# Residual by accumulating transfers into the output staging rows, issued from GpSimd, for all blocks but the last

## The chip, the cores and the metric

One Trainium2 chip, all 8 of its cores. Each core runs the same program on 2 of the 16 sequences, and no core talks to another. The metric is the device time of the slowest core, in microseconds. The engines are TensorE (PE: matmuls, weight loads as PEld), VectorE (DVE), ScalarE (ACT), GpSimd (POOL) and SyncE (SP), which only issues transfers. Each engine works through its own list of instructions strictly in order and waits on semaphores; 16 DMA engines carry the transfers of all queues.

## The reference, cut to what matters

One layer on x of 16 x 2048 x 1024 (float32):

```python
shift, scale, gate = jnp.split(jax.nn.silu(c) @ w_ada + b_ada, 3, axis=-1)
h = rms_norm(x, norm_g) * (1.0 + scale[:, None, :]) + shift[:, None, :]
z = h @ w_in                    # 1024 -> 3072: lru_x | lru_gate | q | k | v | attn_gate
...
y_lru = rg_lru(causal_depthwise_conv(xl), ...) * silu(gl)     # 512 channels
y_att = moba_attention(rms_norm(q), rms_norm(k), v) * silu(ga)  # 8 heads of 64
y = jnp.concatenate([y_lru, y_att], axis=-1) @ w_out
return x + gate[:, None, :] * y
```

The attention is over blocks of 256 positions: each query sees its own block causally and the three past blocks with the highest q . mean(k). The LRU group is a linear recurrence along the sequence. The change is about the last line, `x + gate * y`.

## The kernel before, in words

A core has 2 x 2048 rows. They are worked in 8 stages n of 512 rows (4 tiles u of 128) for the input side, and in 16 blocks B of 256 rows for attention and output. Weights stay on chip in bf16 (WI, WO), loaded from GpSimd's queue at the start.

**Input side.** For each tile SyncE loads x ("xd", line 935), ScalarE squares and sums it, GpSimd makes the reciprocal root, VectorE scales it to HN ("xn", L663). From stage 2 on SyncE transposes HN by DMA into HT ("ht", L950); before that TensorE does. VectorE applies scale and shift ("mo", L679). Then TensorE multiplies by WI: q, k, v, the gates and the LRU input ("zq", "zk", "zv", "zg", "zx", "zl"; L396, L419).

**Attention.** A unit H is a pair of heads of one block (H // 4 is the block), and a group g one pair of blocks of keys. Per group TensorE forms the scores ("qk", L485, L491), ScalarE the exponential (L621, L617 for the block's own), GpSimd masks the block's own ("tri", L900), TensorE multiplies by v ("pv", L512). VectorE normalises the unit ("fin", L845, L848), GpSimd multiplies by the gate to Y ("fy", L910), SyncE transposes Y by DMA into YA ("yd", L956).

**Output.** "ou" (B, x), x from 0 to 3, is a half of 512 columns of one tile a = x // 2 of 128 rows: eight matmuls of 512 columns against WO into one PSUM bank (L525; four with YL, four with YA). VectorE multiplies the bank by the gate into the staging buffer OT (L856), then adds OT to the half of slot X[:, 1 + a] that holds the rows of x (L859), in place. These rows were loaded again by SyncE ("rl", L968), after the previous block's store from the same slot had landed. SyncE stores the slot when both halves are done ("st", L961). OT is one buffer, also used by the choice of blocks ("sel"), so each multiplication first waits for the previous reader of OT.

All TensorE results other than the scores and OB go through three PSUM banks W in turn: a step's bank must have been read by ScalarE and VectorE three steps later (`gw`).

**The order.** What each engine does is one written-out string per engine (PE_ORDER and so on). Each letter names a row of `rows()`, and takes its next entry. Nothing is decided at run time, and an engine that waits holds up all that is behind it in its string. On GpSimd "wg" loads the gate's columns of w_ada and "wo" w_out; its string has the powers "ss" and "rx" for the norms of q and k, the masks, "fy" and the squares "a2". Slots X[:, 0] to X[:, 2] first serve stages 0 and 1 of the input side; later stages load into X[:, 0] alone, and 1 and 2 are the staging rows.

## Time and profile before

| | before |
|---|---|
| median of 3 runs (range) | 805.62 us (804.53 to 806.29) |
| the profiled execution, its own time | 808.02 us |
| its span on the slowest core (7) | 805.5 us |
| spans of the 8 cores | 795.8 to 805.5 us |
| mean granted clock of the cores | 0.982 (core 7) to 0.996 |
| TensorE busy | 730.4 us, 91% |
| VectorE busy | 534.4 us, 66% |
| ScalarE busy | 554.2 us, 69% |
| GpSimd busy | 355.5 us, 44% |
| transfers from SyncE's queue | 62.07 MB, 29.0% of 16 engines |
| transfers from GpSimd's queue | 15.21 MB, 12.8% |

All rows are of core 7. The difference between the time and the span lies outside the first and last instruction. The mean granted clock is relative to 2.4 GHz. Busy time of an engine says what it did, not what it held up: for that each wait has to be read where it stands.

### The profile page before, as it was taken

The numbers are of one execution on the slowest core, as the hardware profiler recorded it, in microseconds if no ns is written. First come the engines' busy times: TensorE is split into PE (matmuls) and PEld (weight loads), VectorE is DVE, ScalarE is ACT, GpSimd is POOL, SyncE is SP. The second block draws the span as 40 slices with busy tenths as digits, with TensorE's granted clock in tenths as the row PEclk, the third lists the DMA queues.
The fourth block names the chain that finished last, engine by engine and source line by source line (L and its number), as shares of the span: only waits on it lengthen the run. The fifth ranks groups of instructions, "written<-read, shape, count | busy, mean of one in ns | idle before, by whom it ended". The sixth has DMA issues, their size and how long they took to land.

```text
span 805.5 us, 20121 instructions; the slowest of 8 cores (795.8 to 805.5 us)
## 1 busy us (share of the span) xinstructions
PE 730.4 (91%) x6656; PEld 379.5 (47%) x6656; DVE 534.4 (66%) x1137; ACT 554.2 (69%) x733; POOL 355.5 (44%) x352
## 2 busy tenths in 40 slices
PE   0277998999999999999999999999999999999985
PEld 0233444445555455545555545445554455555442
DVE  1135787887876879656377778778776678663244
ACT  2122668568868688878989675677686488978870
POOL 7117328626752455311434577635742364313110
PEclk9999899999999999999999999999999999999998
DMA  8999984161247033260321543564114120130223
GB/s 175 177 186 163 170 141 125 53 156 31 90 113 181 16 75 70 76 161 12 109 51 44 127 124 93 129 147 124 36 44 113 59 61 31 47 96 6 63 88 135
DMA packets 68171, 78.55 MB, mean 98 GB/s; under 512 B 45924, under 2 KB 52196, under 8 KB 68072
## 3 DMA queue, kind: packets, MB, share of 16 engines
q1 hardware_dynamic: 58184, 62.07, 29.0%
q0 software_dynamic: 9888, 15.21, 12.8%
q8 instruction: 56, 0.92, 0.5%
q14 instruction: 43, 0.35, 0.2%
HBM read 65.19 MB, written 16.79 MB: 102 GB/s over the span
## 4 chain that ended last, share of the span: by engine, by line
PE 74%; DMA 7%; DVE 5%; ACT 4%; issue 4%; POOL 2%; SPq 2%; DVEq 0%; POOLq 0%; ACTq 0%
PE W L396 25%; PE W L525 13%; PE W L419 9%; PE S L485 8%; PE OB L512 8%; DMA KV<-w_ada 4%; PE S L491 4%; ACT PT L621 3%; DMA HT<-HN 2%; PE W L430 2%; PE W L443 2%; PE W L438 1%; SPq L956 1%; PE W L409 1%; POOL RSC L888 1%
## 5 line engine op out<-in xcount | busy, mean ns | idle before, releaser
L621 ACT ACTIVATE PT<-S 128x1024 bf16<-128x1024 f32 x224 | 222.8, 1023 | 43.0 <-PE S L491 22.5
L396 PE MATMUL W<-HT,WI 128*128 128x512 bf16 x1024 | 245.8, 385 | 4.6 <-DVE GA L740 1.8
L900 POOL TENSOR_TENSOR PT<-PT,CB 128x512 bf16<-128x512 bf16 x64 | 80.3, 1256 | 200.1 <-ACT PT L617 200.1
L888 POOL TENSOR_TENSOR RSC<-SM 128x8 bf16<-128x8 f32 x64 | 116.3, 1818 | 101.7 <-DVE SM L690 92.5
L396 PEld LDWEIGHTS W<-HT,WI 128*128 128x128 bf16 x1024 | 95.0, 99 | 108.7 <-issue 21.3
L512 PEld LDWEIGHTS OB<-KV,PT 128*128 128x128 bf16 x2176 | 91.6, 98 | 59.7 <-issue 37.1
L419 PE MATMUL W<-WI,HT 128*128 128x512 bf16 x480 | 115.2, 385 | 2.0 <-DVE HT L679 2.0
L512 PE MATMUL OB<-KV,PT 128*128 128x65 bf16 x2176 | 111.9, 194 | 4.5 <-POOL PT L900 2.3
L485 PE MATMUL S<-QR,KV 64*128 64x256 bf16 (+1 forms) x1152 | 102.8, 268 | 4.3 <-ACT PT L621 4.3
L525 PE MATMUL W<-WO,YL 128*128 128x512 bf16 x256 | 66.8, 384 | 4.8 <-DMA YA<-Y 4.5
L685 DVE COPY TMP<-W 128x512 f32<-128x512 f32 x64 | 44.0, 689 | 39.8 <-ACT SQ L552 39.2
L419 PEld LDWEIGHTS W<-WI,HT 128*128 128x128 bf16 x480 | 44.4, 98 | 50.4 <-issue 7.3
L491 PE MATMUL S<-UNST,CB 64*128 64x512 bf16 x352 | 67.4, 378 | 0.0
L552 ACT ACTIVATE SQ<-W 128x512 bf16<-128x512 f32 x64 | 38.3, 598 | 41.3 <-PE W L396 32.4
L525 PE MATMUL W<-WO,YA 128*128 128x512 bf16 x256 | 66.6, 383 | 0.0
L485 PEld LDWEIGHTS S<-QR,KV 64*128 64x128 bf16 x1152 | 42.1, 94 | 48.3 <-issue 32.3
L856 DVE TENSOR_TENSOR OT<-W,GATE 128x512 f32<-128x512 f32 x64 | 44.0, 688 | 30.3 <-PE W L525 29.2
L910 POOL TENSOR_TENSOR Y<-FO,GA 128x256 bf16<-128x256 f32 x64 | 46.7, 732 | 31.5 <-DVE FO L848 30.7
L565 ACT ACTIVATE TMP<-W 128x512 f32<-128x512 f32 x64 | 38.4, 600 | 29.9 <-PE W L419 15.9
L617 ACT ACTIVATE PT<-S 128x768 bf16<-128x768 f32 x64 | 51.9, 812 | 7.6 <-PE OB L512 4.5
L859 DVE TENSOR_TENSOR X<-OT,X 128x512 f32<-128x512 f32 x64 | 45.7, 714 | 9.2 <-DVE OT L856 5.7
L560 ACT ACTIVATE KV<-W 128x512 bf16<-128x512 f32 x32 | 19.1, 601 | 42.6 <-PE W L409 27.9
(114 smaller groups left out, 1011.4 us busy)
## 6 DMA issues: line engine op xcount, KB each, us to landing
X<-x SPq DMA_DIRECT2D x63, 512.0 KB, 4.6
out<-X SPq DMA_DIRECT2D x32, 512.0 KB, 3.1
WI<-w_in POOLq DMA_DIRECT2D x5, 1024.0 KB, 55.3
KV<-w_ada POOLq DMA_DIRECT2D x8, 512.0 KB, 23.3
KV<-w_ada POOLq DMA_DIRECT2D x2, 1024.0 KB, 54.0
WO<-w_out POOLq DMA_DIRECT2D x1, 2048.0 KB, 17.4
WI<-w_in POOLq DMA_DIRECT2D x8, 128.0 KB, 33.4
YA<-Y SPq DMA_TRANSPOSE x64, 3.3
```

The source lines that it names most:

```text
L396: o = e.matmul(wb(st)[:, :], WI[:, kt, ft * 128:(ft + 1) * 128], HT[:, n % 2, kt, :], start=(kt == 0), stop=(kt == 7))
L419: o = e.matmul(wb(st)[:, :], HT[:, n % 2, kt, i * 128:(i + 1) * 128], WI[:, kt, c * 512:(c + 1) * 512], start=(kt == 0), stop=(kt == 7))
L485: o = e.matmul(S[g % 2][:, hl * 512 + c0:hl * 512 + c0 + 256 - q0], kk[r, :], q[r, q0:256], start=(slot == 0), stop=(slot == 1 and not mas ...
L491: o = e.matmul(S[g % 2][:, hl * 512:(hl + 1) * 512], bcast(CB[r:r + 64, c:c + 1], [[0, 128]]), bcast(UNST[r:r + 64, B % 2, :], [[0, 2], [1 ...
L512: o = e.matmul(OB[:, (qt * 2 + hl) * 65:(qt * 2 + hl + 1) * 65], PT[:, g % 2, c0:c0 + 128], VR[:, t, (hp * 2 + hl) * 65:(hp * 2 + hl + 1) ...
L525: o = e.matmul(wb(st)[:, :], lhs, WO[:, kt, nh * 512:(nh + 1) * 512], start=(kt == 0), stop=(kt == 7))
L617: e.activation(PT[:, g % 2, :].rearrange("p (a n) -> p a n", a=2)[:, :, 0:384], S[g % 2][:, :].rearrange("p (a n) -> p a n", a=2)[:, :, 0: ...
L621: e.activation(PT[:, g % 2, :], S[g % 2][:, :], AF.Exp).then_inc(a_ex.sem, a_ex.tick(g))
L859: e.tensor_tensor(xr, OT[:], xr, ALU.add).then_inc(d_ot.sem, d_ot.tick((B, i)))
L888: e.tensor_tensor(RSC[:, c:c + 8], sm(S_SSQS + c, S_SSQS + c + 8), bcast(sm(S_NHALF), [[0, 8]]), ALU.pow).then_inc(g_rsc.sem, g_rsc.tick(( ...
L900: e.tensor_tensor(p, p, bcast(TRI, [[0, 2], [0, 2], [1, 128]]), ALU.mult).then_inc(g_tri.sem, g_tri.tick(H))
L910: e.tensor_tensor(Y[:, hp, :, :], FO[:, H % 2, :].rearrange("p (q d) -> p q d", q=2), GA[:, (B % 2) * 2:(B % 2) * 2 + 2, hp * 128:(hp + 1) ...
```

## The change

- "rl" for blocks 0 to 14 moves from SyncE's string to GpSimd's, behind both products of its tile, and becomes an accumulating transfer: the DMA adds the rows of x to what the slot holds.
- For these blocks VectorE multiplies straight into the slot. It waits for the previous block's store from that slot (block 0: for the last reader of the slot in stage 1), and makes no addition. OT isn't used.
- The store waits for the accumulation.
- Block 15 keeps the old way (load, multiply into OT, add), but in other places: tile 0 in X[:, 0], tile 1 in the bytes of HN. SyncE loads them as soon as the last input tile has left these.
- All five strings are written anew. 592 of TensorE's 1067 entries keep their place, and most others move by one to three. At the end ou(14,1) goes from place 1046 to 1058, ou(14,2) from 1059 to 1061, behind the last pv. VectorE's last normalisation, behind ou(14,2) before, is now ahead of ou(14,0). On GpSimd "wg" moves from behind the four reciprocal roots of stage 0 to behind the second mask, "wo" behind two more of these roots. On SyncE the last steps are now: transposes 58 to 61, store (13,0), store (13,1), transposes 62 and 63, load (15,1), stores (14,0), (14,1), (15,0), (15,1).

```diff
@@ rows()
-            [("fy", 0, H) for H in range(64)], row("a2")]
+            [("fy", 0, H) for H in range(64)], row("a2"), [("rl", B, a) for B in range(15) for a in range(2)]]
...
-          [("rl", B, a) for B in range(16) for a in range(2)], [("gl", 0, x) for x in range(4)]]
+          [("rl", 15, a) for a in range(2)], [("gl", 0, x) for x in range(4)]]
@@ build_program()
+    def resid(B, a):
+
+        if B < 15:
+            return X[:, 1 + a, :]
+        return HN[:].rearrange("p a n -> p (a n)").bitcast(F32) if a else X[:, 0, :]
...
+    ld_r = [sig("ld_r%d" % i, 16) for i in range(2)]
@@ dve()
-                xr = X[:, 1 + a, nh * 512:(nh + 1) * 512]
-                w.wait_ge(p_w, m)
-                w.wait_ge(*ot_read)
+                xr = resid(B, a)[:, nh * 512:(nh + 1) * 512]
+                w.wait_ge(p_w, m)
                 w.wait_ge(ld_gate, 2 if B >= 8 else 1)
-                e.tensor_tensor(OT[:], wb(st)[:, :], GATE[:, nh * 512:(nh + 1) * 512], ALU.mult).then_inc(d_w.sem, d_w.tick(m))
-                w.wait_ge(d_w, m)
-                w.wait_ge(ld_x[1 + a], ("r", B, a))
-                e.tensor_tensor(xr, OT[:], xr, ALU.add).then_inc(d_ot.sem, d_ot.tick((B, i)))
-                ot_read = (d_ot, (B, i))
+                if B < 15:
+                    if B:
+                        w.wait_ge(st_out[a], B - 1)
+                    else:
+                        w.wait_ge(d_hn, (1, 1 + a))
+                    e.tensor_tensor(xr, wb(st)[:, :], GATE[:, nh * 512:(nh + 1) * 512], ALU.mult).then_inc(d_w.sem, d_w.tick(m))
+                else:
+                    w.wait_ge(*ot_read)
+                    e.tensor_tensor(OT[:], wb(st)[:, :], GATE[:, nh * 512:(nh + 1) * 512], ALU.mult).then_inc(d_w.sem, d_w.tick(m))
+                    w.wait_ge(d_w, m)
+                    w.wait_ge(ld_x[1 + a], ("r", B, a))
+                    e.tensor_tensor(xr, OT[:], xr, ALU.add).then_inc(d_ot.sem, d_ot.tick((B, i)))
+                    ot_read = (d_ot, (B, i))
@@ pool()
+            elif k == "rl":
+                J = n * 2 + i
+                w.wait_ge(d_w, wn("ou", n, i * 2))
+                w.wait_ge(d_w, wn("ou", n, i * 2 + 1))
+                e.dma_start(out=resid(n, i), in_=x_d[J * 128:(J + 1) * 128, :], accum_op=ALU.add) \
+                    .then_inc(ld_r[i].sem, ld_r[i].tick(n))
@@ sp()
-                w.wait_ge(d_ot, (n, i * 2 + 1))
-                e.dma_start(out=out_d[J * 128:(J + 1) * 128, :], in_=X[:, 1 + i, :]).then_inc(st_out[i].sem, st_out[i].tick(n))
+                if n < 15:
+                    w.wait_ge(ld_r[i], n)
+                else:
+                    w.wait_ge(d_ot, (n, i * 2 + 1))
+                e.dma_start(out=out_d[J * 128:(J + 1) * 128, :], in_=resid(n, i)).then_inc(st_out[i].sem, st_out[i].tick(n))
...
-                if n:
-                    w.wait_ge(st_out[i], n - 1)
-                else:
-                    w.wait_ge(d_hn, (1, 1 + i))
-                e.dma_start(out=X[:, 1 + i, :], in_=x_d[J * 128:(J + 1) * 128, :]) \
+                w.wait_ge(d_hn, (7, 3))
+                if i:
+                    w.wait_ge(ld_h[2], (7, 2))
+                    w.wait_ge(ld_h[3], (7, 3))
+                e.dma_start(out=resid(n, i), in_=x_d[J * 128:(J + 1) * 128, :]) \
```

## Rows read from the trace of the kernel before

**Rows 1.** Busy time by stretch: start:end, length, busy (x instructions), clock, DMA, GB/s.
```profile
core 7: us, PE busy (x) PEld busy (x) DVE busy (x) ACT busy (x) POOL busy (x), PEclk, DMA share, GB/s
0.00:100.00 100.00, 54.85 (x422) 28.07 (x422) 39.45 (x98) 30.69 (x50) 44.52 (x58) 0.97 1.04 173
100.00:700.00 600.00, 584.65 (x5244) 303.83 (x5243) 447.19 (x946) 452.60 (x604) 293.55 (x276) 0.99 0.35 88
700.00:789.00 89.00, 81.93 (x962) 44.09 (x960) 40.81 (x84) 70.87 (x81) 16.95 (x19) 1.00 0.25 73
789.00:806.00 17.00, 9.00 (x34) 3.49 (x32) 6.92 (x10) 0.00 (x0) 0.53 (x1) 0.82 0.36 127
```

**Rows 2.** Waits of SyncE's queue: for whom, us in total, times, longest.
```profile
SPq L67 <- DMA out<-X: 29.4, 13, 5.2
```

**Rows 3.** Timeline of TensorE: start, us, operation; in brackets idle time before, releaser.
```profile
120.60 1.89 PE L396 MATMUL W<-HT,WI 128*128 128x512 bf16 x8 [1.69 <-ACT XL L573]
...
263.71 3.23 PE L396 MATMUL W<-HT,WI 128*128 128x512 bf16 x8 [1.78 <-DVE GA L740]
...
354.69 1.02 PE L525 MATMUL W<-WO,YL 128*128 128x512 bf16 x4 [1.66 <-DMA YA<-Y]
...
625.25 2.96 PE L419 MATMUL W<-WI,HT 128*128 128x512 bf16 x8 [1.95 <-DVE HT L679]
```

**Rows 4.** The end: timeline, then chain of waits, then one stretch.
```profile
776.68 1.94 ACT L621 ACTIVATE PT<-S 128x1024 bf16<-128x1024 f32 x2 [2.20 <-PE OB L512]
...
787.17 0.35 PE L512 MATMUL OB<-KV,PT 128*128 128x65 bf16 x6 [0.68 <-POOL PT L900]
787.27 0.69 DVE L859 TENSOR_TENSOR X<-OT,X 128x512 f32<-128x512 f32 x1 [0.17 <-DVE OT L856]
...
792.09 1.02 PE L525 MATMUL W<-WO,YL 128*128 128x512 bf16 x4 [2.85 <-DMA YA<-Y]
...
784.51 1.74 PE W L525 x8
...
792.09 8.77 PE W L525 x32
...
792.00:796.00 4.00, 3.91 (x12) 1.57 (x13) 1.00 (x2) 0.00 (x0) 0.00 (x0) 0.65 0.58 168
```

**Rows 5.** VectorE: one group of lines, then timeline of blocks 4 and 5.
```profile
L859 DVE TENSOR_TENSOR X<-OT,X 128x512 f32<-128x512 f32 x64 | 45.7, 714 | 9.2 <-DVE OT L856 5.7 <-DMA X<-x 0.2
...
354.57 0.69 DVE L859 TENSOR_TENSOR X<-OT,X 128x512 f32<-128x512 f32 x1
...
368.32 0.68 DVE L856 TENSOR_TENSOR OT<-W,GATE 128x512 f32<-128x512 f32 x1
```

**Rows 6.** Timeline of SyncE's queue around 350 us.
```profile
349.53 0.52 SPq L968 DMA_DIRECT2D X<-x  x1
350.14 1.16 SPq L956 DMA_TRANSPOSE YA<-Y  x1
```

**Rows 7.** GpSimd's issue of a transfer of 128 rows, group of lines: busy, mean ns.
```profile
L866 POOL DMA_DIRECT2D KV<-w_ada x8 | 4.5, 592 | 0.9 <-POOLq L160 0.9
```

**Rows 8.** Transfers of the page: count, KB each, median us from issue to landing.
```profile
X<-x SPq DMA_DIRECT2D x63, 512.0 KB, 4.6
out<-X SPq DMA_DIRECT2D x32, 512.0 KB, 3.1
...
WO<-w_out POOLq DMA_DIRECT2D x1, 2048.0 KB, 17.4
```

**Rows 9.** GpSimd's loads by line (ns; first and last start; landing), second mask.
```profile
L872 POOL DMA_DIRECT2D WI<-w_in x5: 1027/1036/1067, 10.2 to 14.7; - x5
...
DMA to landing us min/median/max: 40.0/55.3/68.5
...
L917 POOL DMA_DIRECT2D KV<-w_ada x2: 760/777/794, 39.1 to 39.8; - x2
...
DMA to landing us min/median/max: 50.9/54.0/57.1
...
81.62 1.15 POOL L900 TENSOR_TENSOR PT<-PT,CB 128x512 bf16<-128x512 bf16 x1 [1.60 <-ACT PT L617]
```

59 lines of the change are left out of this document (30 added, 29 removed).

## The prediction

> **What bounds the kernel now.** I read the busy time by stretches first, then the waits, then the timeline at the places where TensorE is idle. TensorE works 584.7 of the 600 us between 100 and 700 us, against 447 on VectorE, 453 on ScalarE and 294 on GpSimd [rows 1]. The change takes no work from TensorE, so it can win only where TensorE is idle: 45.2 us before 100 us, 15.3 in the long middle, 7.1 from 700 to 789, and 8 in the last 17, of which about 4.6 lie behind its last matmul. The first 100 us are a load phase (DMA engines full, 173 GB/s) that the change leaves alone but for a little. Behind 200 us three idle times are over 1.6 us: 1.78, 1.66 and 1.95 [rows 3]. All end chains of SyncE's: a transposing transfer came late, and VectorE or TensorE waited for it. Two are followed by matmuls at the lower granted clock: eight take 3.23 and 2.96 us where the eight at 120.60 take 1.89, which loses 2.4 us more. From 700 us on most waits are for ScalarE's exponentials. The end is a chain of its own [rows 4]: the last pv matmuls (787.17 to 787.52), the normalisation, GpSimd's product, the transpose of Y, then 2.85 us idle until 792.09. The clock falls here too: its mean is 0.65 from 792 to 796, so most of that time is at the lower of the two levels (1.2 and 2.4 GHz), and the 32 matmuls behind the idle time take 8.77 us where four groups at 1.74 would take 7.0.
>
> **The change, part by part.** The sum is made against the profiled execution's own 808.02 us (span 805.5); the median of the runs shown, 805.62, is 2.4 lower and takes the same difference.
>
> *VectorE.* 60 of 64 additions go: 60 x 0.714 = 42.8 us [rows 5]. The multiplication stays, with another destination. VectorE is busy 75% of the middle and TensorE 97%, so nearly all of this lies beside TensorE's work. What it can shorten is the rest of the middle's 15.3 us, 9.9 when the three above are set aside, in many small pieces with several engines behind them. I take -0.5; the ends are 0 and -3, if shorter backlogs also bring masks and normalisations forward.
>
> *SyncE.* 30 reloads leave its queue, and with them the waits for the previous store (29.4 us, thirteen times [rows 2]). SyncE works strictly in order, and this is on the path: the reload at 349.53 (0.52 us) stands right ahead of the transpose at 350.14 for which TensorE idles 1.66 us [rows 6]. The bytes don't go, only the place in the queue, and the transposes still take their time. The three idle times with their clock falls are 5.4 + 2.4 = 7.8 us. I take a third, -2.5: at each place one issue of half a microsecond, and one clock fall spared; the ends are 0 and -6.
>
> *GpSimd.* 30 accumulating issues are added; no such transfer is in the trace. The nearest plain ones, 128 rows each, cost the engine 0.59 us [rows 7], those with 1024 rows 1.04 [rows 9]: 30 x 0.6 = 18 us, at most 31, on an engine that is idle half the time. Each waits for two products of VectorE, and behind it on the queue stand the masks (for pv), the powers and copies for the norms of q and k, and the products Y. I take +1; the ends are 0 and +5 (30 issues with a sixth of a microsecond on the path each).
>
> *A longer way to the slot's next use.* Before: add, store, reload, add. After: both multiplications, GpSimd's issue, the accumulation (landing time L), SyncE's store, then the next block's multiplication into the same slot, which holds a PSUM bank until then. A plain load lands in 4.6 us, a store in 3.1; below, L is bounded by 4.6, above by 17.4, the 2 MB load on GpSimd's queue [rows 8]. The accumulation must read its destination too, so I take load and store together, 7.7 us. The tightest place: the last value of a slot of block 4 is ready at 354.57 + 0.69, block 5's product for it starts at 368.32, 13.1 us later [rows 5]. GpSimd's wait and issue 1.3, L 7.7, SyncE's issue 0.5 and the store 3.1 are 12.6: it fits by half a microsecond, and most blocks have more time. But SyncE now stands at stores with transposes behind them. +1 (0 to +5; more only in the slow rival).
>
> *The start.* Loading the gate's columns of w_ada moves from 39 us to behind the second mask, which ran at 81.6. What is ahead of it in that queue lands 68.5 us after an issue at 14.7, so its bytes could not flow before 83 anyway; it lands at about 97 either way [rows 9]. 0 (-1 to +2).
>
> *The end.* ou(14,1) moves from ahead of the last unit's matmuls to between them, ou(14,2) behind the last pv, so two output groups (3.5 us) and not one lie under the chain to Y's transpose; on VectorE the last normalisation moves ahead of all of block 14's products, where it stood behind an addition (787.27 to 787.96). The chain from the last pv, 4.57 us, becomes 4.4, and 0.9 us of it stay uncovered, not 2.85. The last pv is not a whole group (1.74) earlier: ScalarE's pieces set the pace there. It stands idle 2.20 us ahead of 776.68 [rows 4], for pv matmuls behind the output group that now goes elsewhere, so the bounds are 0 and 1.74. I take 0.5. The last block starts 0.7 us earlier, and an idle time of 0.9 should keep the clock up: another 8.77 - 7.0 = 1.8. Together -2.5. Against it: block 14's last accumulation. Its product is ready 4.4 us after the last pv, it is issued at 5.3 and lands at 13.0, and its store stands ahead of block 15's, whose last would be ready at 13 too. Three stores then go at once: +1.5. In all -1 (ends -3 and +1).
>
> Sum: -0.5 - 2.5 + 1 + 1 + 0 - 1 = -2.0; the profiled execution comes to 806.0 and the median to 803.6.
>
> A rule bears on the stores' terms. The row shows a plain load of 512 KB at 4.6 us [rows 8]. The Trainium skill, "Collectives: The Full Stack" (The bandwidth ceiling), says that a sum in the DMA path costs throughput not for the adding but because it reads two sources, by about a factor of two. No row here shows it; as an estimate by that page L would be 9.2, 1 us over the tightest place and 1.5 more at the end, and the sum about +0.5.
>
> **The rivals.**
> *Slow accumulation (slower).* L is three plain loads, 14 us. The tightest place is then short by 14 + 4.9 - 13.1 = 5.8 us, of which TensorE's other two PSUM banks hide some 3, and the places with less slack than 19 us add 1 to 2: +5. At the end block 14's last store can't issue before 5.3 + 14 = 19.3 us after the last pv, 6.3 later than with L = 7.7. So -2 + 5 + 6.3 = +9.3, 815. It decides from L = 9 at the end and from 8.2 at the tightest place. For it: the destination is read as well, and a GpSimd transfer took 17.4 us. Against: that one had four times the bytes, and the middle uses a third of the DMA engines.
> *GpSimd's queue.* A wait for a late product holds masks and norms. 30 issues of 1 us, a tenth on the path, and five waits of 0.5: +5.5, and the other terms -3: 808. For: each issue waits in order for two products. Against: half the engine is free.
> *No change.* The idle times come up elsewhere in the new orders: 805.6. For: TensorE is bound by its own work, and its 7.1 us from 700 to 789 are not VectorE's. Against: the 2.85 us at the end have a known cause.
> *All SyncE chains close.* -6 there, -2.5 at the end, +1 on GpSimd: 798. For: each of the three places is SyncE's. Against: the bytes stay.
> *That it doesn't do what it says* would show as 64 additions left; nothing speaks for it.
>
> **Chances.** Forecast, with its own range 800 to 805: 0.42; all chains closed 0.12; no change 0.18; GpSimd's queue 0.11; slow accumulation 0.17. A measurement of this kernel tells about 0.2%, 1.6 us, from no change; a fifth of the forecast's case lies within it as does a little of GpSimd's. Faster 0.48, within 0.22, slower 0.30. The range 797 to 811 leaves out some 5 in a hundred below and 12 above.
>
> **What would show it.** VectorE's busy time falls by 43 us to about 491, with 4 additions left; GpSimd's rises by 18 to 30. Accumulations land in 7 to 9 us; over 10 the slow rival holds, and VectorE's products then wait for stores. SyncE's waits for stores vanish and waits for accumulations come. The idle time ahead of the last block is about 1 us, at full clock behind it, and the last three stores go within 1 us of each other. If the middle's idle time is still 15 us, SyncE's term was wrong; if new waits behind accumulations sum to over 5 us, the prediction falls.

## The result and the profile after

The changed kernel takes 824.17 us (median; 823.26 to 828.92) against 805.08 us for the kernel before, timed beside it: a ratio of 1.0255, 95% interval 1.0224 to 1.0286. It is slower by 2.5%, and the forecast, 803.6 with a range up to 811, missed it. The profiled execution took 823.26 us with a span of 821.6.

The page of the kernel after, its slowest core (core 7): busy time, one group of lines, three kinds of transfers.

```profile
PE 732.6 (89%) x6656; PEld 380.9 (46%) x6656; DVE 494.0 (60%) x1077; ACT 552.4 (67%) x733; POOL 372.1 (45%) x382
...
L868 DVE TENSOR_TENSOR X<-W,GATE 128x512 f32<-128x512 f32 x60 | 41.0, 687 | 44.6 <-PE W L533 42.6
...
X<-x SPq DMA_DIRECT2D x32, 512.0 KB, 4.6
out<-X SPq DMA_DIRECT2D x31, 512.0 KB, 3.2
X<-x POOLq DMA_DIRECT2D x30, 512.0 KB, 6.0
```

The change does what it says: VectorE has 494 us of work left, 60 products and 4 additions where there were 64 of each [rows 5], and 30 transfers moved to GpSimd's queue. They land in 6.0 us (median), faster than the 7.7 taken. So VectorE's work went as forecast, and the slow accumulation that the forecast feared did not come.

The stretches of [rows 1] from 100 us on, the last two with other borders:

```profile
core 7: us, PE busy (x) PEld busy (x) DVE busy (x) ACT busy (x) POOL busy (x), PEclk, DMA share, GB/s
...
100.00:700.00 600.00, 574.01 (x5104) 298.07 (x5104) 407.30 (x877) 439.37 (x589) 301.40 (x295) 0.98 0.40 86
700.00:806.00 106.00, 96.91 (x1110) 51.50 (x1105) 43.03 (x99) 83.43 (x97) 26.41 (x30) 1.00 0.26 62
806.00:822.00 16.00, 7.83 (x36) 3.21 (x34) 6.22 (x9) 0.00 (x0) 1.69 (x2) 0.90 0.83 234
```

TensorE stands idle for 26 us of the middle instead of 15.3, although VectorE has 40 us less to do there. SyncE stands at a store until its rows are complete. Its waits at stores on core 7, first in before (for VectorE's additions), then in after (for accumulations):

```profile
SPq L67 <- DVE X L859: 167.3, 21, 29.8
```

```profile
SPq L67 <- DMA X<-x: 133.1, 20, 27.6
```

So SyncE waited at stores in before too, and in total longer (beside the 29.4 us at reloads [rows 2]). Nor is it new that something ready is queued behind such a wait: on core 7 of before the input of Y's unit 53 was ready at 687.0, and its transpose was issued at 699.5, behind a store that waited until 699.0. It cost nothing, because TensorE's next output group came at 714.9. What counts is whether the transfer behind the store comes later than TensorE needs it. In after one does. The chain of waits of core 0 from 515 to 540 us (start, us, what; small steps left out), TensorE at its end, and three lines of the timeline: VectorE's last product for the store's rows, GpSimd's accumulation, and Y's unit 39:

```profile
518.95 5.38 DMA X<-x
...
524.40 0.34 SPq L985
...
524.83 1.42 SPq L971
...
526.34 2.01 SPq L977
...
529.73 0.53 SPq L985
...
530.31 1.61 SPq L956
...
532.01 4.58 DMA YA<-Y
...
536.72 3.56 PE W L533 x8
...
536.72 1.86 PE L533 MATMUL W<-WO,YL 128*128 128x512 bf16 x4 [3.19 <-DMA YA<-Y]
...
509.55 0.69 DVE L868 TENSOR_TENSOR X<-W,GATE 128x512 f32<-128x512 f32 x1 [0.49 <-PE W L533]
...
518.95 0.92 POOL L932 DMA_DIRECT2D X<-x  x1
...
522.13 0.98 POOL L925 TENSOR_TENSOR Y<-FO,GA 128x256 bf16<-128x256 f32 x1
```

Read it from the end. TensorE idles 3.19 us for the transpose of Y's unit 39, and the eight matmuls behind the idle time run at the lower granted clock (3.56 us, where 1.9 is usual). That transpose was issued at 532.01, but its input, the product on GpSimd, had been ready since 523.1. Ahead of it on SyncE stood the first store of block 8 (L985, released at 524.4), then a transpose of HN, two of Y, the second store and a load of x, which had piled up behind that store. All eight cores show this idle time, 2.4 to 4.5 us long; before has none over 1.2 us there.

The store was late by two delays, not one. VectorE's last product for its rows ended at 510.2. GpSimd came to the accumulation 8.7 us later, in its own order, and the accumulation took 5.38 us. Over all 30 accumulations the first delay has a median of 7.3 us, on every core; the landing has 6.0.

To see where the time goes on all cores, I took from the timeline of VectorE the starts of its output products (the first of a block, and the last of all) and the difference to the same product of before, core by core. The table gives the medians of the eight differences, in us, for this kernel and those of the experiments. Single cores scatter by up to 9.5 us at block 0 between kernels with the same orders. The medians of e13 and e17, which are the same kernel, lie 1.4 to 3.8 us apart in one column, but their losses from block 6 to block 11 only 1.2 us; so read differences between columns, to about 1.5 us, rather than a column. Each row is one profiled execution: e13's was its fastest (806.96 us, the others up to 816.76), e5's its slowest, e17's its median. The last column is the time from the last product to the end of the span (before: 4.5).

| kernel | block 0 | block 6 | block 11 | last product | product to end |
|---|---|---|---|---|---|
| after | 5.4 | 1.9 | 11.8 | 12.8 | 6.8 |
| e1 plain copy | 3.9 | 0.0 | 4.6 | 4.7 | 5.3 |
| e2 8 columns | 4.2 | 0.6 | 2.0 | 1.3 | 4.5 |
| e3 weight loads early | 4.4 | 2.1 | 12.9 | 12.2 | 6.9 |
| e4 old way, new orders | 4.0 | 9.7 | 20.1 | 27.1 | 4.5 |
| e5 new way, old compute orders | 2.1 | 4.4 | 5.7 | 10.1 | 4.5 |
| e7 SyncE by readiness | 3.9 | 2.4 | 10.6 | 10.7 | 6.8 |
| e13 the same, x first | 2.3 | 0.0 | 0.6 | 0.2 | 7.1 |
| e17 the same again | 4.5 | 1.4 | 3.2 | 4.0 | 6.9 |
| e16 x first, 8 columns | 5.7 | 1.2 | 1.1 | 1.6 | 4.5 |

After loses 5 us before block 0's first product, wins 3.5 back by block 6, loses 10 between blocks 6 and 11, and 2.3 behind the last product.

Another place is near 470 us: all cores of before idle 1.0 to 1.5 us there, four of after 1.0 to 1.7, three 2.3 to 3.9, and core 7, the slowest, 7.39. Its chain of waits around 461 us, and TensorE's wait that it led to:

```profile
460.58 15.24 DMA HT<-HN
...
479.44 0.59 PE L438 MATMUL W<-CB,RSXH 128*128 128x128 bf16 x4 [7.39 <-DVE GA L748]
```

A transpose of HN took 15.24 us. An accumulation was issued 0.9 us behind it from the other queue, took 14.3 us itself, and landed at the same moment. On no core of before did a transpose of HN take over 8.3.

### The profile page after: what moved, and what is told of

It reads as the page before. It is cut to its first block, busy times and chain, and to the rows that moved or that the text cites. A ratio compares the mean times of both kernels' runs of the same rounds, so it can differ in the third digit from the quotient of the medians.

```text
span 821.6 us, 19953 instructions; the slowest of 8 cores (802.9 to 821.6 us)
## 1 busy us (share of the span) xinstructions
PE 732.6 (89%) x6656; PEld 380.9 (46%) x6656; DVE 494.0 (60%) x1077; ACT 552.4 (67%) x733; POOL 372.1 (45%) x382
## 4 chain that ended last, share of the span: by engine, by line
PE 63%; DMA 13%; ACT 6%; issue 6%; DVE 5%; POOL 4%; SPq 1%; ACTq 0%; DVEq 0%; POOLq 0%
PE W L404 20%; PE W L533 11%; PE W L427 8%; PE OB L520 7%; PE S L493 7%; DMA KV<-w_ada 6%; DMA X<-x 4%; PE S L499 4%; ACT PT L629 3%; DMA HT<-HN 2%; PE W L438 1%; PE W L451 1%; PE W L417 1%; POOL RSC L903 1%; PE W L446 1%
## 5 line engine op out<-in xcount | busy, mean ns | idle before, releaser
L629 ACT ACTIVATE PT<-S 128x1024 bf16<-128x1024 f32 x224 | 223.2, 1024 | 44.4 <-PE OB L520 20.1
L915 POOL TENSOR_TENSOR PT<-PT,CB 128x512 bf16<-128x512 bf16 x64 | 77.2, 1206 | 227.6 <-ACT PT L625 218.4
L903 POOL TENSOR_TENSOR RSC<-SM 128x8 bf16<-128x8 f32 x64 | 114.6, 1802 | 80.8 <-DVE SM L698 78.5
L427 PE MATMUL W<-WI,HT 128*128 128x512 bf16 x480 | 114.8, 384 | 0.8 <-DVE KV L716 0.4
L625 ACT ACTIVATE PT<-S 128x768 bf16<-128x768 f32 x64 | 51.8, 810 | 25.5 <-PE OB L520 15.8
L427 PEld LDWEIGHTS W<-WI,HT 128*128 128x128 bf16 x480 | 45.0, 99 | 50.9 <-issue 6.2
L868 DVE TENSOR_TENSOR X<-W,GATE 128x512 f32<-128x512 f32 x60 | 41.0, 687 | 44.6 <-PE W L533 42.6
L573 ACT ACTIVATE TMP<-W 128x512 f32<-128x512 f32 x64 | 38.2, 600 | 29.4 <-PE W L404 16.6
L925 POOL TENSOR_TENSOR Y<-FO,GA 128x256 bf16<-128x256 f32 x64 | 49.1, 768 | 18.1 <-DVE FO L856 17.5
L919 POOL TENSOR_TENSOR LR<-LR 128x512 f32<-128x512 f32 x32 | 35.2, 1101 | 37.0 <-ACT LR L605 37.0
L908 POOL COPY RSXH<-RSC 128x512 bf16<-128x512 bf16 x64 | 46.4, 742 | 7.3 <-POOL RSC L903 6.2
## 6 DMA issues: line engine op xcount, KB each, us to landing
KV<-w_ada POOLq DMA_DIRECT2D x2, 1024.0 KB, 13.9
```

Of the source, the lines that this page charges most:

```text
L427: o = e.matmul(wb(st)[:, :], HT[:, n % 2, kt, i * 128:(i + 1) * 128], WI[:, kt, c * 512:(c + 1) * 512], start=(kt == 0), stop=(kt == 7))
L625: e.activation(PT[:, g % 2, :].rearrange("p (a n) -> p a n", a=2)[:, :, 0:384], S[g % 2][:, :].rearrange("p (a n) -> p a n", a=2)[:, :, 0: ...
L629: e.activation(PT[:, g % 2, :], S[g % 2][:, :], AF.Exp).then_inc(a_ex.sem, a_ex.tick(g))
L903: e.tensor_tensor(RSC[:, c:c + 8], sm(S_SSQS + c, S_SSQS + c + 8), bcast(sm(S_NHALF), [[0, 8]]), ALU.pow).then_inc(g_rsc.sem, g_rsc.tick(( ...
L908: e.tensor_copy(RSXH[:, i % 2, :].rearrange("p (a d) -> p a d", d=64), bcast(RSC[:, i * 8:i * 8 + 8], [[1, 8], [0, 64]])).then_inc(g_rs.se ...
L915: e.tensor_tensor(p, p, bcast(TRI, [[0, 2], [0, 2], [1, 128]]), ALU.mult).then_inc(g_tri.sem, g_tri.tick(H))
```

## The experiments

The ratios are against before, timed beside it on the same chip.

**What the transfers cost: e1 and e2.** The accumulation becomes a plain copy, or shrinks to 8 of the 1024 columns.

```diff
-e.dma_start(out=resid(n, i), in_=x_d[J * 128:(J + 1) * 128, :], accum_op=ALU.add)
+e.dma_start(out=resid(n, i), in_=x_d[J * 128:(J + 1) * 128, :])                                   # e1
+e.dma_start(out=resid(n, i)[:, 0:8], in_=x_d[J * 128:(J + 1) * 128, 0:8], accum_op=ALU.add)       # e2
```

> The changed kernel with one thing undone: the 30 transfers from GpSimd's queue copy x into the slot instead of adding it (so the output is x alone in blocks 0 to 14). Same queue, same bytes written, same orders and waits. The kernel before is at 805, the changed one at 824. Theory A1 (the accumulation itself is what disturbs: it reads its destination too, and transposes in flight beside it are stretched, 15.2 us for one of HT and 12.5 us for one of Y): the longest transposes fall back to about 8 us, the 7.4 us idle time before TensorE's 479 us goes, time 812 to 816. Theory A2 (any transfer from a second queue that runs between the transposes does it): landing times of transposes stay up to 12 to 15 us, time 821 to 825. Theory B (the new orders): 821 to 825.

> The changed kernel with the 30 accumulating transfers cut to 8 columns of 1024 (so x is added in 8 columns only): the issues on GpSimd, all waits and all orders stay, the bytes go. Theory A (the bytes of these transfers beside the transposes, whether for the sum or for the queue): no transposes over 8 us, the idle times at 479 and 554 us shrink, time 811 to 815; what is left above 805 is the start. Theory B (the orders): 820 to 825, with idle times where they are. GpSimd's issues as such (0.92 us each) would show in both e1 and this one as no gain.

Measured: e1 813.38 us, ratio 1.0138 (1.0113 to 1.0163); e2 806.86, 1.0061 (1.0037 to 1.0085). Landing times fall from 6.0 us to 4.1 and to 2.3. e1 lies in the time that theory A1 gave, but not all of that theory's signs came: one transpose of Y near 113 us still takes 14.0 us and one of HN 10.2, and near 470 us TensorE still idles up to 3.9 us. e2 gained more than any of its theories gave. So 75% of the loss hangs on how long the transfers last and what they move. These two can't say by which way: a longer transfer delays transposes beside it, and it also holds SyncE longer at the store.

**The start: e3.** The loads of w_ada's gate columns and of w_out go back to their earlier places on GpSimd's queue (ahead of step ss(0,4) and of xl(1,2)).

```diff
+    move(pool, ("wg", 0, 0), ("ss", 0, 4))
+    move(pool, ("wo", 0, 0), ("xl", 1, 2))
```

> The changed kernel with two loads of weights back in their old places on GpSimd: the gate's columns of w_ada right behind stage 0's reciprocal roots (39 us), w_out ahead of stage 1's third root (101 us and not 109.6). Theory B1 (w_out, now issued 2.2 us before the load of x at 111.8, delays that load to 122, and TensorE idles 3.8 us and then runs at the lower clock): the idle time at 124 us falls to 1 to 2 us on the slow cores and the clock holds, 4 to 7 us gained, 817 to 820. Theory A (all of it lies in the transfers of the middle): no change, 823 to 825.

Measured: 821.13 us, 1.0238 (1.0209 to 1.0267). It lies between the two theories' ranges, and beside the 1.0255 it is no difference that can be told.

**The old way in the new orders: e4.** SyncE loads the residual right behind each slot's store and VectorE adds, in all 16 blocks; the compute orders stay the new ones.

```diff
+    for st in [q for q in pool + sp if q[0] == "rl"]:
+        (pool if st in pool else sp).remove(st)
+        k, n, i = st
+        sp.insert(sp.index(("st", n - 1, i)) + 1 if n else sp.index(("yd", 0, 4)), st)
```

> The new orders with the old way of the residual for all 16 blocks: loads from SyncE's queue, each right behind the store of the slot it reuses, multiplication into OT, addition. Theory A (transfers from GpSimd's queue disturb): time 806 to 812, the landing times of transposes below 9 us. Theory B (the orders themselves are worse on the chip): 818 to 825; the new orders count on 43 us less of VectorE, so some 3 us of this may be VectorE's. SyncE waits behind each store for about 3 us here, which both theories share.

Measured: 832.41 us, 1.0378 (1.0347 to 1.0409), the slowest of all, and outside both theories. SyncE waits 95.9 us for stores there (31 times; 29.4 us in before). The reload behind a store holds the queue for the store's 3 us, everywhere. My placing of the reloads did that, so e4 prices a blocked queue, not the orders.

**The new way in the old compute orders: e5.** Orders of before on TensorE, ScalarE and VectorE; the accumulations put into GpSimd's old order.

> The new way of adding x (accumulating transfers from GpSimd's queue) with the orders of before on TensorE, ScalarE and VectorE. GpSimd has the order of before with the 30 accumulations put in where the products were ready in the trace of before; SyncE's stores stand where the accumulation should have landed, behind the transposes that are ready by then. Theory 'the new orders cost it': the compute orders of before are restored, so most of the loss goes: 0.998 to 1.006 times before (800 to 807 us). Theory 'the transfers cost it' (an accumulation in flight delays the transposes beside it, whatever the order): most of the loss stays: 1.013 to 1.022 (812 to 819 us), with transposes of HN or Y that land later than 9 us.

Measured: 818.73 us, 1.0204 (1.0168 to 1.0241). I took this for "the transfers cost it" at first. Its trace shows otherwise. The chain of waits of core 1 (first two rows) and TensorE's row:

```profile
486.11 1.22 SPq L971
487.38 8.95 DMA X<-x
...
498.78 1.44 PE L427 MATMUL W<-WI,HT 128*128 128x512 bf16 x3 [3.35 <-DVE X L868]
```

The load of x for the next tile was issued behind a transpose of HN that became ready at the same moment, and landed 8.95 us later. That is one of the longest: the median of the loads right behind such a transpose is 4.7 us in e5, with 30 of 176 over 6 us. In both orders that I had generated by readiness (e5 and e7) I had put these loads second. The idle time ahead of the last block, 5.8 to 6.3 us on all cores, was the transpose of Y beside two accumulations (5.7 us), with the old tail, which covers little.

**SyncE's order by readiness: e7, e13, e17.** The changed kernel with nothing but SyncE's order altered: each load and transpose stands where its input was ready, each store where its accumulation had landed, read from three cores of the trace. Around block 8:

```diff
-xd6.2 ht6.1 st7.1 xd6.3 ht6.2 st8.0 ht6.3 yd37 yd38 st8.1 xd7.0 yd39 yd40
+ht6.1 xd6.2 st7.1 yd37 ht6.2 xd6.3 yd38 yd39 ht6.3 xd7.0 yd40 st8.0 st8.1     # e7
+xd6.2 ht6.1 st7.1 yd37 xd6.3 ht6.2 yd38 yd39 xd7.0 ht6.3 yd40 st8.0 st8.1     # e13, e17
```

> The changed kernel with only SyncE's order altered: each transpose and load of x stands where its input was ready in the trace of the changed kernel, each store where its accumulation had landed, so that no ready transpose is queued behind a store that still waits. In the trace of the changed kernel SyncE stood 2 to 9 us at such stores (the transpose for Y's unit 39 was ready at 523.1 and issued at 532.0 on core 0, behind a store that waited until 529.7) and all eight cores then show TensorE idle for 2.4 to 4.5 us at a low clock after it. Theory 'SyncE stands at stores with ready transposes behind them': that idle time is under 1 us on all cores, and the kernel is 4 to 8 us faster than the changed one, 1.016 to 1.021 times before. Theory 'the transfers themselves are late': the transposes are issued earlier and land no earlier, and it stays at 1.023 to 1.028.

Measured: 818.28 us, 1.0182 (1.0151 to 1.0212), inside what the first theory gave. The idle time near 545 us is gone on all eight cores, but a new one came near 520 us. The chain of waits of core 1 and TensorE's row:

```profile
510.75 1.22 SPq L971
512.01 7.58 DMA X<-x
...
522.53 0.38 PE L438 MATMUL W<-CB,RSXH 128*128 128x128 bf16 x4 [2.33 <-DVE TMP L693]
```

It is e5's pattern: the load behind the transpose. So e13 moves only the loads of x back ahead of the transposes, and e17 is the same kernel again with more executions.

> SyncE's order by readiness as in the earlier run, with one difference: each load of x goes ahead of the transpose of HN that becomes ready with it, as in the changed kernel, where the earlier run had it behind (on core 1 a load issued 1.2 us behind such a transpose then landed after 7.6 us, and TensorE was idle for 2.3 us). Theory 'every issue on SyncE ahead of a load of x counts, the rest is the transfers': the idle time near 520 us shrinks by about 1.2 us on all cores, the one near 545 us stays away, and the time is 1.011 to 1.017 times before. Theory 'SyncE's order is spent, the loss is in the transfers and the compute orders': no more than 1 us from the earlier run's 1.018, so 1.017 to 1.019.

> SyncE's order alone once more, beside the three that vary it, so that they can be compared on one chip and with more rounds (its first interval, 1.008 to 1.020, is wide). From its profile: 1.005 to 1.012. If it is over 1.015 the profile with the small loss was not typical, and the loss is not SyncE's order's.

Measured: e13 811.54 us, 1.0142 (1.0083 to 1.0200); e17 810.67, 1.0095 (1.0065 to 1.0126). In the table the stretch from block 6 to block 11 loses 0.6 and 1.8 us instead of 9.9. The windows of core 4 from 440 to 620 us, first of after, then of e17 (columns as above):

```profile
440.00:620.00 180.00, 170.84 (x1355) 87.97 (x1378) 132.05 (x272) 125.69 (x174) 103.56 (x102) 0.98 0.44 101
```

```profile
440.00:620.00 180.00, 177.10 (x1431) 90.80 (x1430) 134.54 (x282) 130.84 (x181) 108.50 (x107) 1.00 0.46 102
```

The accumulations are the same, they land no sooner (on core 4 6.5 us, at most 9.2; after 6.1 and 8.4), and the DMA share is no lower. TensorE works 177.1 of 180 us, as in before (177.24). That shows the middle's loss to be the order of SyncE's queue. That it is the stores' place in it is read from the traces, since these runs rewrite the whole order: e7, e13 and e17 have the new places of the stores in common, and none has the idle time near 545 us. In e17 two transposes of Y still stand ready behind a waiting store, for 15 and 5 us near 725 us, and no idle time of TensorE there is for them. Whether GpSimd's accumulations issued sooner would have done as well was not run.

**What is left of the transfers: e16 (and e8).** SyncE's good order, accumulations of 8 columns; e8 is the same with e7's order.

> The last run's order of SyncE, with accumulations of 8 of the 1024 columns, so nearly all of x is left out of the sum in blocks 0 to 14. It tells what the bytes of the accumulations still cost once no ready transfer stands behind a waiting store. Theory 'the transfers collide with the transposes whatever the order': 0.5% or more faster than the same order with whole accumulations. Theory 'the bytes hurt only through SyncE's waits': within 0.3% of it, apart from the 2.3 us at the end, which go with the short accumulations.

> SyncE's order by readiness (as in the run before that altered only this) and, at the same time, accumulations of 8 of the 1024 columns, so that nearly all of x is left out of the sum in blocks 0 to 14; issues and waits stay. Theory 'two causes, bytes and order': with both gone only what the compute orders cost stays, 0.998 to 1.004 times before, and against the changed kernel's 1.0255 the bytes are the larger part (the order alone gave 1.018, the bytes alone 1.006). Theory 'the compute orders are the cause of the middle's loss': 1.006 to 1.012, and block 11's first product still comes over 4 us late against block 6's.

Measured: e16 805.06 us, 1.0032 (1.0016 to 1.0049); e8 808.68, 1.0079 (1.0064 to 1.0095). Between e17 and e16 lie 0.63%, 5 us, of which 2.4 stand behind the last product (6.9 against 4.5 us). About 2.6 us are left for the bytes everywhere else, which is no more than the intervals leave open, and lies between the two theories. In the changed kernel's own order the same cut, e2, brought 1.9%: by these runs about two thirds of what the bytes cost came through SyncE's order. e8 missed the 0.998 to 1.004 of its first theory, and the second theory's sign did not come either (from block 6 to block 11 it loses 0.3 us). It agrees with e7's reading: without the bytes the misplaced loads still cost 0.5% (1.0079 against 1.0032).

**Start and end in the good order: e14, e15, e18.** e14 adds e3's two moves. e15 treats block 14 like block 15: residual loaded by SyncE behind block 13's stores, added on VectorE; block 15's second load goes ahead of unit 62's transpose. e18 has both.

```diff
-                if B < 15:
+                if B < 14:
...
+    pool.remove(("rl", 14, 0))
+    pool.remove(("rl", 14, 1))
+    sp.insert(sp.index(("yd", 0, 62)) + 1, ("rl", 14, 0))
+    sp.insert(sp.index(("yd", 0, 62)) + 2, ("rl", 14, 1))
+    move(sp, ("rl", 15, 1), ("yd", 0, 62))
```

> The last run's order of SyncE (loads of x ahead of transposes, stores where the accumulation has landed) and, besides, the loads of w_ada's gate columns and of w_out back at their earlier places on GpSimd's queue. In the changed kernel the loads of w_out were issued 2.2 us ahead of a load of x. Theory 'the start's loss is these two loads': the first product of block 0 comes 2 us or more earlier than in the last run (median of the cores against before: 2.3 late there), and the time is 0.2 to 0.4% below that of the next run's order alone. Theory 'SyncE's order alone explains it, the start is scatter between cores': no difference of more than 0.2%. In either case the profile's stretch from block 6 to block 11 loses under 2 us against before, where the changed kernel lost 9.9; that confirms or refutes what the last run's profile showed.

> The last run's order of SyncE, and block 14 treated as block 15: its residual is loaded by SyncE behind block 13's stores and added on VectorE, so no accumulation is left at the end and block 14's stores can go about 7 us earlier. In the changed kernel the time from the last product to the end of the span was 6.8 us (median of the cores) against 4.5 before. Theory 'three stores waiting for accumulations cost the end 2.3 us': that time falls to about 4.6, and the kernel is 0.2 to 0.3% faster than with SyncE's order alone: 1.000 to 1.010 times before. Rival 'the two additions more stand in the last chain instead': it stays over 6 us.

> All that the runs so far gave back, at once: SyncE's order by readiness with the loads of x first, the loads of w_ada's gate columns and of w_out at their earlier places, and block 14 added on VectorE. Against before, SyncE's order alone was 1.0095, with the early loads 1.0048, with block 14 on VectorE 1.0069. If the gains add up: 1.0095 - 0.0047 - 0.0026 = 1.002, between 1.000 and 1.004. If they overlap (both only shift which core is the slowest): 1.004 to 1.006. Below 0.998 the accumulations would pay after all.

Measured: e14 806.51 us, 1.0048 (1.0035 to 1.0062); e15 808.20, 1.0069 (1.0047 to 1.0090); e18 806.02, 1.0041 (1.0026 to 1.0056). The time behind the last product falls to 4.5 us in e15, as expected. e14's gain over e17 is 0.47%, with intervals that don't touch: the place of the two weight loads counts once the middle is right. Where it counts is not shown: block 0's first product is 2.6 us late in e14, 4.5 in e17, but 2.3 in e13. e15's gain over e17 in time is within the noise. e18 lies on the border between the two expectations; the gains overlap more than they add up. With everything put right that I found, the accumulating way is still 0.4% slower than before.

**The end without accumulations: e6, e11.** e6 is the kernel of before with only the change's tail.

```diff
+    move(pe, ("ou", 14, 0), ("qk", 63, 282))
+    move(pe, ("ou", 14, 1), ("pv", 63, 286))
+    move(pe, ("ou", 14, 2), ("ou", 14, 3))
+    move(dve, ("fin", 0, 63), ("ou", 14, 0))
```

> The kernel of before with only the change's tail: the products of block 14's output move to where the new orders have them (its first group ahead of the last unit's last score group, its second between the last unit's pv matmuls, its third behind them), and the last normalisation goes ahead of block 14's products on VectorE. No accumulation, everything else as before. By the end term of the prediction without the stores' cost: the idle time ahead of the last block falls from 2.8 us to about 1 and the clock holds behind it, so 2 to 4 us faster, 0.995 to 0.9975 times before. Rival, 'ScalarE's pieces or the transpose of Y set the end anyway': within 1 us, 0.999 to 1.001.

Measured: 812.40 us, 1.0114 (1.0094 to 1.0134), a miss in size and sign. The chain of waits of core 3 from VectorE's last addition on, and TensorE:

```profile
787.67 0.70 DVE X L870
...
788.43 2.98 DMA out<-X
...
791.47 0.34 SPq L979
...
791.90 1.15 SPq L967
...
793.14 3.18 DMA YA<-Y
...
796.46 3.57 PE W L536 x8
...
796.46 1.86 PE L536 MATMUL W<-WO,YL 128*128 128x512 bf16 x4 [8.52 <-DMA YA<-Y]
```

GpSimd's last product ended at 786.2, and its transpose was issued at 793.14. Ahead of it on SyncE stood block 14's store, now later, and the reload that waits for that store. It is the change's own fault in small: an output moved later on TensorE, and SyncE's queue not moved with it. e11 keeps the tail and gives block 15's residual its own slots (as the change does), loads it ahead of unit 58's transpose, and puts block 14's stores behind the last transpose:

```diff
+    move(sp, ("rl", 15, 0), ("yd", 0, 58))
+    move(sp, ("rl", 15, 1), ("yd", 0, 58))
+    move(sp, ("st", 14, 0), ("st", 14, 1))
```

> The kernel of before, with additions on VectorE and SyncE's reloads, and with three things of the change's end: block 14's output groups between the last unit's matmuls, block 15's residual loaded ahead of the last units into slots of its own, and block 14's stores behind the last transpose of Y on SyncE's queue. The tail alone had made the kernel 1.1% slower, because the store of block 14's first rows, which waits for their addition, and the reload behind it stood ahead of the last transpose (TensorE idle 8 us). Theory 'the tail's gain is real once no transpose is queued behind a store': idle time ahead of the last block about 1 us and no clock fall, 0.995 to 0.998. Rival 'the last block's additions and three stores set the end': 0.999 to 1.001.

Measured: 802.07 us, 0.9987 (0.9975 to 0.9998). The idle time is as expected, here on core 0:

```profile
785.52 1.02 PE L546 MATMUL W<-WO,YL 128*128 128x512 bf16 x4 [0.72 <-DMA YA<-Y]
```

The gain is smaller. From the last pv matmuls (780.86) to the last block it takes 4.66 us, where before took 4.85 on this core (777.43 to 782.28). And the last pv matmuls come no earlier: core 0 was 3.4 us late at block 13 by scatter, and is 3.43 late at them. The output groups that now lie under the chain only changed places with idle time. What is gained is the clock. In before the last 32 matmuls take 8.75 us on five cores and 7.07 on cores 3, 4 and 5, behind the same idle time of 2.8 us; in e11 they take 7.07 on all. From the end of the last pv matmuls to the end of the span that makes 17.9 to 18.0 us on the five cores of before, 16.2 to 16.3 on the three, and 16.8 to 17.0 on all of e11, whose last stores end 0.7 us later behind the last matmul. The time lies between the two theories: e11 is the fastest kernel run, by 0.13%, an interval that only just leaves out no gain.

**e9** is e5 with the change's tail on TensorE and VectorE:

> The new way of adding x with the compute orders of before (as in the run before) and with the change's tail: two groups of block 14's output lie between and behind the last unit's pv matmuls. In the run without the tail TensorE stood 5.8 to 6 us ahead of the last block on most cores, for a transpose issued beside two accumulations that took 5.7 us. Theory 'the tail order hides the last transpose': that idle time falls to about 3 us and the kernel to 1.013 to 1.017 times before. Theory 'block 14's accumulations delay the last transpose by what is hidden': no gain, 1.019 to 1.023.

Measured: 812.38 us, 1.0132 (1.0116 to 1.0149). The idle time ahead of the last block is 0.73 us (core 0), less than expected; the tail order does hide a late transpose.

**The transfers by themselves: e10, e12.** No computation is left in these. e10, core 0: by line, the duration of the issue in ns, and landing times. L390 is a plain load, L394 an accumulation, L416 a transpose, each alone; L427 a transpose beside an accumulation; beside a plain load (not shown) it is 5.0 as well.

> A measurement by itself; all of the layer's computation is left out and the output is only copied blocks of x. Eight times each, one after the other with waits between: a plain load of 512 KB from GpSimd's queue alone, the same as accumulation alone, the transpose of HN (256 KB) from SyncE's queue alone, then load and transpose issued together, then accumulation and transpose issued together. Theory 'an accumulation in flight delays the transposes beside it': the transpose lands in 3 us alone, 4 to 5 beside the plain load and 7 or more beside the accumulation. Theory 'the late transposes in the changed kernel were a matter of queues and order': beside the accumulation it lands within 1.5 us of what it takes beside the plain load. The accumulation alone: 5.5 to 6 us against about 4 for the plain load.

```profile
L390 POOL DMA_DIRECT2D X<-x x8: 527/530/692, 7.8 to 36.3; - x8
DMA to landing us min/median/max: 3.4/3.5/3.7
...
L394 POOL DMA_DIRECT2D X<-x x8: 851/859/889, 40.3 to 80.9; - x8
DMA to landing us min/median/max: 5.1/5.3/5.4
...
DMA to landing us min/median/max: 3.0/3.0/3.2
...
L427 SPq DMA_TRANSPOSE HT<-HN x8: 1232/1232/1233, 156.4 to 205.1; - x8
DMA to landing us min/median/max: 3.1/5.1/5.6
```

Beside one transfer from the other queue a transpose takes 5 us instead of 3, and it does not matter which kind the transfer is. My theory that an accumulation is special for it fell here. e12 puts a load of x and two transposes of HN on SyncE's queue and one transfer beside them. The landing of the second transpose, core 0: nothing beside, an accumulation issued at once, a plain load issued later.

> A measurement by itself; all of the layer's computation is left out and the output is only copied blocks of x. SyncE issues, eight times each, the burst in which the changed kernel's slowest transpose stood: a load of x (512 KB), then the two transposes of HN. Beside it on GpSimd's queue: nothing; a plain load of 512 KB at once; an accumulation at once; a plain load about 2 us later; an accumulation about 2 us later. Alone a transpose took 3.0 us, beside one plain load 5.0, beside one accumulation 5.1. Theory 'it is the number of bytes in flight, of whatever kind': the second transpose takes about 5 us with nothing beside, 7 with a plain load and 8 with an accumulation. Theory 'the accumulation is special when several transposes are queued': over 11 us with it, and at least 3 more than beside the plain load. If none is over 9, the 15 us of the changed kernel come from something that this burst lacks.

```profile
L442 SPq DMA_TRANSPOSE HT<-HN x8: 1589/2291/2440, 9.6 to 51.6; - x8
DMA to landing us min/median/max: 3.7/4.4/4.5
...
L464 SPq DMA_TRANSPOSE HT<-HN x8: 2254/2892/3993, 121.7 to 200.9; - x8
DMA to landing us min/median/max: 6.8/8.2/13.6
...
L475 SPq DMA_TRANSPOSE HT<-HN x8: 1712/1990/2680, 211.5 to 288.2; - x8
DMA to landing us min/median/max: 6.7/9.9/11.5
```

A plain load at once gave 6.0, at most 6.9; the later accumulation 7.7, at most 10.9 here and 15.8 on core 3. The medians with a plain load and with an accumulation overlap; only the longest ones belong to the accumulation. So the 15.24 us of core 7 can come about without anything else of the kernel (here too the accumulation beside the longest ones takes as long, 13.9 us on core 0), but neither theory was met in its numbers, and what decides whether one of these transposes takes 5 or 15 us stays open.

## Why the prediction was wrong, point by point

*What bounds the kernel.* Right: TensorE, with SyncE's chains as the places where it idles.

*VectorE*, -0.5. The 43 us went and lay beside other work, as said. No run isolates what remained.

*SyncE*, -2.5 (0 to -6). The three idle times [rows 3] are gone on core 7 of after (two other cores still have 1.1 and 1.6 us near 634), and between block 0 and block 6 all cores win, 1.9 to 5.5 us each. The size fits, though no run shows how much of it is the reloads' and how much the new compute orders'.

*GpSimd*, +1. An issue costs 0.92 us, not 0.6, 27.2 us in all, inside the bound of 31. VectorE's products hold the engine for 15.1 us in seven waits. None of the long idle times shown above ends a wait behind them, but no run takes the issues away, so the term is not tested.

*A longer way to the slot's next use*, +1 (0 to +5). **This is the step that failed.** L was taken at 7.7 us and is 6.0, but "GpSimd's wait and issue 1.3" was taken from an engine that is free at once: the wait for GpSimd's order alone has a median of 7.3 us (0.6 in e5, with GpSimd's old order). The slot survived it, as VectorE waits for a store only 1.1 us in all (core 7). But the term priced only the slot, and ended with the words "But SyncE now stands at stores with transposes behind them. +1". That sentence should have been worked out. A store is now released some 13 us after the last product of its rows, where an addition of 0.7 us released it, and SyncE is strictly in order. So for each of the 30 stores the question was which transfers stand behind it and when TensorE needs them. At block 8 the answer was five issues, which took 7.6 us behind the store before unit 39's transpose, on top of 1.2 at the store. The price was +10 us between blocks 6 and 11, and e13 and e17 show it: with SyncE's order alone altered, 8 to 9 of the 10 come back. The forecast's sentence "The bytes don't go, only the place in the queue" missed that the wait had moved to a new place too.

*Beside it*, transfers from two queues at once were taken to cost nothing ("the middle uses a third of the DMA engines"). A transpose beside one is at 5.0 instead of 3.0 (e10); what the whole transfers cost outside the end, 2.6 us (e17 to e16), is not clear of noise.

*The start*, 0 (-1 to +2). The move of w_out's load was not costed at all, and the load of the gate's columns does not land "at about 97 either way": on core 2 of after TensorE waits for it,

```profile
100.93 3.57 PE L456 MATMUL W<-KV,SMB 128*2 128x512 bf16 x8 [2.25 <-DMA KV<-w_ada]
```

and one to five cores of each kernel with the late load and the new compute orders wait 1.5 to 2.4 us here. With the early load no core of before waits over 1.3 us, none of e3 and e18 over 1.0; two cores of e14 wait 1.3 and 1.6 us, and 3 us sooner. Putting both back is worth 0.47% in the good order (e17 to e14), 3.8 us, nearly twice my upper bound. In the changed kernel itself it was covered by the middle's loss (e3). The rest of the 5 us before block 0's first product is in all runs with the new compute orders, 2.3 to 5.7 us, and 0.6 to 2.1 in e5, e6 and e11 with the old ones. It is not settled how much of it is the order and how much scatter.

*The end*, -1. The idle time is 0.73 us at full clock, as worked out (0.9):

```profile
807.49 1.02 PE L533 MATMUL W<-WO,YL 128*128 128x512 bf16 x4 [0.73 <-DMA YA<-Y]
...
813.34 3.27 SPq L985 DMA_DIRECT2D out<-X  x3
...
816.70 0.73 SPq L985 DMA_DIRECT2D out<-HN  x1
```

The start of the last block came 0.2 us earlier, not 0.7, since no run shows the last pv matmuls to have moved (e11). The 1.8 for the clock came as 1.7 on core 7 and four others; three cores of before had no fall to give back. The three stores at once cost 2.3, not 1.5 (e15 gives them back). From the end of the last pv matmuls to the end of the span core 7 takes 18.4 us instead of 18.0, and the eight cores 18.1 to 19.3 instead of 16.2 to 18.0. So the end is +0.4 on the core that the sum was made for, and up to about +3 on others, and not -1.

*The rule on sums.* By itself an accumulation lands in 5.3 us and the plain load from the same queue in 3.5 (e10), 1.5 times as long. The Trainium skill, "Collectives: The Full Stack" (The bandwidth ceiling), gives about a factor of two in throughput, for the reduce-scatter that it measures; for this transfer the measurement decides, and in the kernel it is 6.0 against 4.1 (e1), the same 1.5. The estimate of 9.2 us by that page did not come.

*The rivals.* "Slow accumulation" gave 815 and so was nearest, yet by a mechanism that did not happen: it needed L over 8.2 and VectorE's products waiting for stores. None of the rivals was a transpose that comes too late for TensorE behind a waiting store. The text came near it among what would show the prediction wrong ("if new waits behind accumulations sum to over 5 us"), and such waits came, but their sum says little: e17 still has 65 to 75 us of them and loses hardly anything in the middle. The mechanism had no price and no chance of its own, so the range ended at 811.

## What to carry to other kernels

When a wait is moved from one engine to another, list every instruction queued behind its new place on an in-order queue, with the time at which each is ready and the time at which its reader needs it, and price those that come later than that. The wait's own length, its sum and the free resource say little: in after a transpose of Y was held 24 us for nothing (unit 18), and one held 8.9 us cost 3.2 us of idle time and a clock fall (unit 39). Count in the wait of the new issuer too, which does not come to the transfer when it is ready but when its order does. When an edit moves work on one engine's order, move the queue that serves it with it, or it costs more than it gains (e6). Generating the queue's order from the ready times of a profile gave back 29% of the loss with the loads of x behind the transposes that are ready with them (e7), and 44 and 63% with the loads ahead (e13, e17): of two issues that are ready together the one on the longer chain goes first.

## What the runs showed of the hardware

An accumulation of 512 KB from GpSimd's queue costs that engine 0.86 us alone and 0.92 in the kernel, against 0.53 and 0.64 for a plain load, also where it moves 8 columns (0.92). Two transfers issued together by the two queues slow each other: beside a transpose of HN a plain load takes 5.0 instead of 3.5, and an accumulation 6.4 instead of 5.3; the transpose takes 5.0 or 5.1 instead of 3.0 (e10). On SyncE's own queue the order of a load of x and a transpose of HN that are ready together decides who is quick: load first, the load takes 4.2 us at the median and at most 6.9, the transpose 4.8 (e17); transpose first, it takes 3.1 and the load 4.3 (e7) to 4.7 (e5), but in every sixth to ninth case over 6 and up to 9.2. Transposes of HN of over 10 us came on no core of before, e2 and e16, on two of after and on five each of e13 and e17, where TensorE idled at most 2.4 us at any place from 130 to 780 us; one of Y near 112 us took 10.8 to 13.2 us on all cores of after, 7.9 to 11.5 in before and at most 7.0 in e17. Behind the same idle time of 2.8 us, in one execution of before, the granted clock fell on five cores and held on three.
